# Splitting one weight unit in two halves, turning all of x earlier and adding unread transposes at the start of an encoder layer

## The chip, the cores and the metric

The kernel runs on one core of a Trainium2 chip. The metric is the device time of one execution in microseconds (us). Before the change it was run three times: 736.77 us is the median, the runs lie between 736.56 and 736.91 us. A separate, profiled execution gave the trace that is read below.

## The reference

One layer of an encoder over 512 tokens of 1024 channels, batch 1. What matters here is its beginning, in which a conditioning vector `c` modulates the normalised input and the result is multiplied by `w_in`:

```python
c_act = jax.nn.silu(c)
mod = (c_act @ w_mod[l] + b_mod[l])[:, None, :]
sh1, sc1, g1, sh2, sc2, g2 = jnp.split(mod, 6, axis=-1)
h = rms_norm(x) * (1.0 + sc1) + sh1
z = h @ w_in[l]
u_pool, q, k, v, g, r_f, r_b = jnp.split(z, split_at, axis=-1)
...
x = x + g1 * mix
h = rms_norm(x) * (1.0 + sc2) + sh2
x = x + g2 * moe_ffn(h, w_router, b_router, w1[l], w3[l], w2[l])
```

The first 512 columns of `z` are `u_pool`, the input of a pooling mixer; the others feed gated linear attention. `mix` is both mixers times `w_out`. The feed-forward part routes each token to 2 of 32 experts. All weights are float32, and `w1`, `w3`, `w2` of all experts are read once.

## The kernel before

The kernel is one program with an instruction stream written by hand for each engine and semaphores between them. It works on tiles of 128 partitions: the 1024 channels are 8 chunks (`KD`), the 512 tokens 4 tiles (`NT`).

**Weights** come as units of 2 MB, [128, 8, 512] floats, into nine slots: eight of `ring` and `mid`. `STREAM` gives each unit its slot, and the loop over `STREAM` (L468 to L473) is also the order in which SyncE (SP) issues them, all into one queue: m0, m2, u, m1, m3, qk, m4, v, g and so on. m0 to m3 are columns of `w_mod` (the shift in m0 and m1, the scale in m2 and m3, the first four of the eight chunks of channels in m0 and m2, the last four in m1 and m3); u, qk, v, g are columns of `w_in`. A unit of a reused slot waits until its old content is used up (`used_up`); qk follows m2 in slot 1, so it waits for the job "mr2", m3 follows m0 and waits for "mr0".

**PE's jobs** stand in `JOBS`, in order; job j writes PSUM bank j mod 8 and may start only when the job eight places before has been read out (`start`, `read_out`). At the start of the program:
- `x_transposed(k)` (L595), jobs xT0 to xT7: four 128x128 transposes turn chunk k of the normalised x; VectorE (DVE) copies the bank to `h_raw` (L1411).
- `mod_rows(i)` (L583), jobs mr0 to mr3: eight matmuls of 32x512 give a row of 512 modulation values from unit m_i, in four partial sums; ScalarE (ACT) copies the bank to `modr` (L1148).
- `mod_columns(b, i)` (L590): four matmuls of 128x1 turn those rows into columns; two of them make a job, mcol0 (rows 0 and 2) or mcol1 (rows 1 and 3). DVE adds the biases (L1419, L1420).
- `mixed(k)` on ACT (L1165) applies scale and shift to chunk k of `h_raw`; `high_and_low(k)` on DVE (L1434, L1435) splits the result into a rounded part `h_hi` and a rest `h_lo`.
- `high_parts` on ACT (L1161) and `low_weights` on DVE (L1430) split the weights in the same way, chunk by chunk, into `w_hi` and `w_lo`, four chunks deep (`DEPTH`).
- `product` (L631): per chunk k, four banks times three matmuls (hi·hi, hi·lo, lo·hi), 12 of 128x512. The product of u calls `h_part(k)` ahead of chunk k: ahead of k=1 it runs `mod_rows(1)`, ahead of k=2 `mod_columns(1)` and `mod_rows(3)`, ahead of k=3 `mod_columns(3)`. Chunks 4 to 7 of h need mcol1.

Each engine runs its stream in order, so the place of an instruction in the stream decides what stands behind its wait. ACT issues some DMAs in its stream too (`const_tmp` L1174, `wr` L1178).

After u come qk, v and g in the same way, the attention, `w_out`, the router, and then 16 pairs of experts. There SP issues one unit whenever a slot is used up (L481); the first units go in ahead, and four of the following ones as halves once PE is through with parts of the first pair. Ahead of the experts PE already has calls of `unread(n, b)` (L844): n transposes of the identity into a bank that nobody reads.

Of the kernel before, what the change touches and what calls it, by code (L numbers as in the profile page):

```python
# [33 lines left out]
P = 128  # L34
# [56 lines left out]
def constants():  # L91
# [20 lines left out]
    for w, (_, _, ed) in zip(WINDOWS, POOL_AT):  # L112
# [9 lines left out]
STATES = ((0, 0), (1, 0), (0, 1), (1, 1))  # L122
JOBS = ([f"xT{k}" for k in range(4)] + ["mr0", "xT4", "xT5", "mr2", "xT6", "mcol0", "xT7", "mr1", "mr3", "mcol1"]
        + [f"u{i}" for i in range(4)] + ["r", "q0", "q1", "k0", "k1"] + [f"gk{i}" for i in range(4)]
# [17 lines left out]
def arrival(name):  # L142
# [14 lines left out]
              + [f"hT{t}{hf}" for t in range(NT) for hf in range(2)] + ["lg"])  # L157
OUT_VECTOR = ([f"xT{k}" for k in range(7)] + ["mcol0", "xT7", "mcol1"]
              + [f"att{d}{h}" for d in range(2) for h in range(HEADS)]
# [8 lines left out]
def build(nc, A, out, g2_row, x1_row):  # L168
    ctx = ExitStack()
    with ctx:  # L170
# [168 lines left out]
        def sems(names):  # L339
# [22 lines left out]
            "rank_cols onehot_ready gathered turned xg_ready pt_psum pt_ready w_ready")  # L362
        a_half = sem("first_pair_half_done")
        a_done, sil_ready, hid_ready, t_done, hidt_ready = sems(
            "up_done sil_ready hid_ready hid_transposed hidt_ready")
# [97 lines left out]
        def _(sp):  # L463
# [4 lines left out]
            for name, slot in STREAM.items():  # L468
                if arrival(name) > 1:
                    used_up(sp, [n for n in NAMES if STREAM[n] == slot][arrival(name) - 2])  # L470
                elif slot == MIDDLE:
                    sp.wait_ge(job_done, JOB["xT7"] + 1)
                sp.dma_start(unit(slot, KD), pre_source(name)).then_inc(landed[slot], 16)  # L473

            def expert_unit(n, half=None):
# [84 lines left out]
        def _(pe):  # L560
# [26 lines left out]
            def mod_columns(b, i):  # L587
# [3 lines left out]
                return last  # L591

            def x_transposed(k, b):
                for t in range(NT):
                    last = nc.tensor.transpose(b[:, t * P:(t + 1) * P], xn[:, t, k * P:(k + 1) * P], ident)  # L595
                last.then_inc(job_done, 1)
# [6 lines left out]
            mod_rows(0)  # L603
            x_transposed(4, start("xT4"))
            x_transposed(5, start("xT5"))
            mod_rows(2)
            before_last = start("xT6")
            columns = start("mcol0")
            mod_columns(columns, 0)
            x_transposed(6, before_last)  # L610
            mod_columns(columns, 2).then_inc(job_done, 1)
            x_transposed(7, start("xT7"))
            later_rows = {i: start(f"mr{i}") for i in (1, 3)}
            later_columns = start("mcol1")

            def h_part(k):
# [218 lines left out]
            def h2_transposed(t):  # L835
                h2_tile(pe, t)
                for hf in range(2):
# [4 lines left out]
                    last.then_inc(job_done, 1)  # L842

            def unread(n, b):  # L844

                for _ in range(n):
                    nc.tensor.transpose(b[:, 0:P], ident, ident)

# [285 lines left out]
        def _(act):  # L1134
# [15 lines left out]
            def high_parts(c0, c1):  # L1150

                for c in range(c0, c1):
                    name = SPLIT[c // KD]
                    if c % KD == 0 or c == c0:
                        act.wait_ge(landed[STREAM[name]], 16 * arrival(name))
# [12 lines left out]
            mod_copy(0)  # L1168
            mod_copy(2)
            read_out(act, "mcol0")  # L1170
            for k in range(4):
                mixed(k)
                high_parts(k, k + 1)
            act.dma_start(ct, A["const_tmp"]).then_inc(tmp_in, 16)  # L1174
# [218 lines left out]
        def _(dve):  # L1393
# [18 lines left out]

            for k in range(7):
                raw_out(k)
# [22 lines left out]
            mod_cols(0)  # L1437
            for k in range(4):
                high_and_low(k)
                low_weights(k, k + 1)  # L1440
                if k == 0:
                    raw_out(7)
            low_weights(4, 6)
# [512 lines left out]
```

## Time and profile before

| | |
|---|---|
| median of 3 runs | 736.77 us |
| profiled execution, whole | 735.71 us |
| its span (first to last instruction) | 733.8 us |
| PE busy | 679.6 us, 93% |
| DVE busy | 343.6 us, 47% |
| ACT busy | 175.0 us, 24% |
| DMA, mean | 354 GB/s |
| chain that ended last | PE 77%, DMA 14%, DVE 5% |

The span leaves out 1.9 us of the profiled execution's own time. "Busy" is the sum of an engine's instructions. The chain that ended last is followed back from the last instruction to whatever released it; a stretch in it is work that sets the end. In a timeline, "[idle before <-releaser]" tells how long the engine had stood still and what it waited for; SPq and ACTq are DMA issues.

### The profile page before, as it was taken

The page shows a single profiled execution, that of the slowest core. Times are in us where ns is not written, and L with a number is a line of the kernel's source. Part 1 is how long each engine was busy: PE and PEld are TensorE (multiplying, and loading weights), DVE is VectorE, ACT ScalarE, POOL GpSimd, SP SyncE. Part 2 cuts the span into 40 slices and gives each one's busy share as a digit, 9 for nine tenths or more (in the row PEclk, how much of TensorE's full clock was granted, in tenths as well). Part 3 has the DMA queues.
Part 4 walks back from the last instruction along what each step waited for, and adds up shares of the span by engine and source line. Part 5 has one row for each costly group of instructions (what it writes and reads, how often), then busy time and mean ns, then how long its engine had stood idle before and what let it go on. Part 6 is the DMA issues. An engine that isn't in the chain of part 4 may idle for free.

```text
span 733.8 us, 8998 instructions
## 1 busy us (share of the span) xinstructions
PE 679.6 (93%) x3685; PEld 366.6 (50%) x3685; DVE 343.6 (47%) x628; ACT 175.0 (24%) x310; POOL 56.0 (8%) x55
## 2 busy tenths in 40 slices
PE   2799999999998899999999989779999999999893
PEld 2477787776877334344344344233443444443442
DVE  3554988798976323333333343132333333332236
ACT  4433467333342121011011021100210210210104
POOL 2006900100001000000000000000000000000000
PEclk9999999999999899999999999888999999999997
DMA  9997354755378799999999999999999999999962
GB/s 326 388 375 279 115 207 165 271 190 230 126 283 321 279 417 422 428 425 429 424 426 427 426 427 427 425 430 426 423 428 428 427 425 426 427 427 424 428 261 114
DMA packets 39642, 259.60 MB, mean 354 GB/s; under 512 B 4239, under 2 KB 4623, under 8 KB 26417
## 3 DMA queue, kind: packets, MB, share of 16 engines
q1 hardware_dynamic: 34992, 250.11, 83.3%
q0 software_dynamic: 2688, 4.88, 1.8%
q10 hardware_dynamic: 1920, 4.04, 1.5%
q8 instruction: 30, 0.49, 0.3%
q14 instruction: 12, 0.09, 0.0%
HBM read 259.39 MB, written 4.19 MB: 359 GB/s over the span
## 4 chain that ended last, share of the span: by engine, by line
PE 77%; DMA 14%; DVE 5%; SPq 1%; issue 1%; ACT 1%; DVEq 0%; POOLq 0%
PE bank L940 27%; PE bank L631 17%; PE bank L949 12%; DMA ring<-in_w 8%; PE bank L957 3%; DMA ring<-in_w_mod 3%; PE bank L958 3%; DMA xg_rows<-x_rows,keep 2%; PE bank L903 2%; PE bank L965 1%; DVE x L1725 1%; SPq L473 1%; PE bank L755 1%; PE bank L911 1%; PE bank L583 1%
## 5 line engine op out<-in xcount | busy, mean ns | idle before, releaser
L940 PE MATMUL bank<-ring,low 128*64 128x512 f32 x928 | 230.0, 603 | 5.6 <-DMA ring<-in_w 4.8
L940 PEld LDWEIGHTS bank<-ring,low 128*64 128x64 f32 x928 | 74.0, 139 | 124.3 <-issue 124.3
L1725 DVE TENSOR_TENSOR x<-x,bank 128x512 f32<-128x512 f32 x136 | 84.1, 682 | 78.2 <-PE bank L958 77.4
L949 PE MATMUL bank<-ring,low 128*64 128x512 f32 x432 | 113.3, 595 | 0.9 <-DVE x L1725 0.9
L949 PEld LDWEIGHTS bank<-ring,low 128*64 128x64 f32 x432 | 35.3, 137 | 66.1 <-issue 64.4
L1715 DVE SCALAR_TENSOR_TENSOR y_raw<-bank,keep,g2b 128x512 f32<-128x512 f32 x32 | 24.0, 751 | 87.4 <-PE bank L949 87.4
L1793 DVE TENSOR_TENSOR low<-low,bank 128x512 f32<-128x512 f32 x16 | 11.0, 688 | 106.9 <-PE bank L940 106.9
L957 PE MATMUL bank<-y_hi,slot_tok 128*128 128x512 f32 x128 | 53.5, 418 | 0.2 <-DVE y_lo L1720 0.2
L1354 ACT COPY low<-bank 128x512 f32<-128x512 f32 x16 | 9.4, 586 | 172.4 <-PE bank L911 172.4
L958 PE MATMUL bank<-y_lo,slot_tok 128*128 128x512 f32 x128 | 50.3, 393 | 0.0
L1892 POOL DMA_INDIRECT xg_rows<-x_rows,keep x17 | 16.9, 997 | 413.9 <-PE bank L903 359.9
L1364 ACT CAST y_hi<-y_raw 128x512 fp32r<-128x512 f32 x32 | 19.8, 618 | 106.2 <-DVE y_raw L1715 106.2
L940 PE MATMUL bank<-mid,low 128*64 128x512 f32 x96 | 42.5, 595 | 0.7 <-DMA ring<-in_w 0.7
L631 PE MATMUL bank<-h_hi,w_hi 128*128 128x512 f32 x96 | 39.2, 408 | 2.9 <-ACT w_hi L1161 2.8
L957 PEld LDWEIGHTS bank<-y_hi,slot_tok 128*128 128x128 f32 x128 | 24.0, 187 | 29.9 <-issue 25.2
L631 PE MATMUL bank<-h_hi,w_lo 128*128 128x512 f32 x96 | 38.0, 395 | 0.0
L631 PE MATMUL bank<-h_lo,w_hi 128*128 128x512 f32 x96 | 37.9, 395 | 0.0
L949 PE MATMUL bank<-mid,low 128*64 128x512 f32 x80 | 35.4, 595 | 0.0
L1430 DVE TENSOR_TENSOR w_lo<-ring,w_hi 128x512 fp32r<-128x512 f32 x32 | 25.1, 785 | 21.4 <-ACT w_hi L1161 21.4
L1720 DVE TENSOR_TENSOR y_lo<-y_raw,y_hi 128x512 fp32r<-128x512 f32 x32 | 22.2, 692 | 21.9 <-ACT y_hi L1364 21.9
L1352 ACT ACTIVATE low<-bank 128x512 f32<-128x512 f32 x16 | 9.6, 598 | 95.3 <-PE bank L940 95.3
L1161 ACT CAST w_hi<-ring 128x512 fp32r<-128x512 f32 x32 | 19.8, 618 | 36.1 <-PE bank L631 36.0
(249 smaller groups left out, 889.5 us busy)
## 6 DMA issues: line engine op xcount, KB each, us to landing
ring<-in_w SPq DMA_DIRECT2D x84, 2048.0 KB, 23.9
ring<-in_w_mod SPq DMA_DIRECT2D x11, 2048.0 KB, 12.6
mid<-in_w SPq DMA_DIRECT2D x11, 2048.0 KB, 23.0
ring<-in_w_in SPq DMA_DIRECT2D x4, 2048.0 KB, 22.7
ring<-in_w SPq DMA_DIRECT2D x8, 1024.0 KB, 8.3
ring<-in_w_out SPq DMA_DIRECT2D x2, 2048.0 KB, 10.3
x<-in_x SPq DMA_DIRECT2D x4, 512.0 KB, 6.4
mid<-in_w_mod SPq DMA_DIRECT2D x1, 2048.0 KB, 22.7
```

The lines of the kernel that those rows point to most:

```text
L631: last = mm(out_, lhs, rhs, start=k == 0 and n == 0, stop=stop and n == 2)
L940: last = mm(bk[e * CAP:(e + 1) * CAP, :], xb[:, k, e * CAP:(e + 1) * CAP], unit(n % SLOTS, KD)[:, k, :], start=k == 0, stop=k == KD - 1)
L949: last = mm(bk[e * CAP:(e + 1) * CAP, :], hid_t[:, k, e * CAP:(e + 1) * CAP], unit(n % SLOTS, KF)[:, k, hf * 512:(hf + 1) * 512], start=k ...
L957: mm(bk[:, :], slot_tok[:, buf, t * P:(t + 1) * P], hi[:, c], start=True, stop=False)
L958: return mm(bk[:, :], slot_tok[:, buf, t * P:(t + 1) * P], lo[:, c], start=False, stop=True)
L1161: nc.scalar.copy(w_hi[:, c % DEPTH, :], raw_chunk(c)).then_inc(w_hi_ready, 1)
L1364: nc.scalar.copy(y_hi[:, c], y_raw[:, c]).then_inc(yh_ready, 1)
L1430: v.tensor_tensor(lo, raw_chunk(c), hi.bitcast(F32), ALU.subtract).then_inc(w_lo_ready, 1)
L1715: return v.scalar_tensor_tensor(raw[:, c], (Y0, Y1)[hf][:, :], w_slot[:, buf:buf + 1], g2b[:, c], ALU.mult, ALU.mult)
L1720: return v.tensor_tensor(lo[:, c], raw[:, c], hi[:, c].bitcast(F32), ALU.subtract)
L1725: return v.tensor_tensor(acc[:, t, c], acc[:, t, c], bk[:, :], ALU.add)
L1892: return g_.indirect_dma_start(rows_[:, :], None, x1_row, bass.IndirectOffsetOnAxis(ap=row_of[:, buf:buf + 1], axis=0), bounds_check=S - 1 ...
```

## The change

Four edits, all in the first stretch of the program:

1. SP issues u as two halves of 1 MB (chunks 0 to 3, chunks 4 to 7). The first half keeps u's place, ahead of m1, and has a semaphore of its own, `u_begun`; the second is issued right behind m3. ACT's `high_parts` waits for `u_begun` for chunks 0 to 3 and for the old semaphore from chunk 4 on.
2. PE turns xT6 and xT7 right behind xT4 and xT5, and runs `mod_columns` of row 0 ahead of `mod_rows(2)`. The jobs are renumbered with it, so other banks are used.
3. PE runs 4 unread transposes behind `mod_rows(2)` and 14 behind the last `mod_columns` of mcol0. They write the bank of mr1 before it is begun. `unread` itself is only moved up in the file.
4. ACT casts chunk 0 of w_hi ahead of `mixed(0)` (and chunk k+1 ahead of `mixed(k+1)`); DVE computes `w_lo` of chunk k ahead of `high_and_low(k)`, and its copy of xT7 stands with the other seven.

```diff
-JOBS = ([f"xT{k}" for k in range(4)] + ["mr0", "xT4", "xT5", "mr2", "xT6", "mcol0", "xT7", "mr1", "mr3", "mcol1"]
+JOBS = ([f"xT{k}" for k in range(4)] + ["mr0", "xT4", "xT5", "xT6", "xT7", "mr2", "mcol0", "mr1", "mr3", "mcol1"]
...
+                if name == "u":
+                    sp.dma_start(unit(slot, KD)[:, 0:KD // 2, :], pre_source(name)[:, 0:KD // 2, :]).then_inc(u_begun, 16)
+                    continue
                 sp.dma_start(unit(slot, KD), pre_source(name)).then_inc(landed[slot], 16)
+                if name == "m3":
+                    second = slice(KD // 2, KD)
+                    sp.dma_start(unit(STREAM["u"], KD)[:, second, :], pre_source("u")[:, second, :]).then_inc(
+                        landed[STREAM["u"]], 16)
...
             mod_rows(0)
-            x_transposed(4, start("xT4"))
-            x_transposed(5, start("xT5"))
-            mod_rows(2)
-            before_last = start("xT6")
+            for k in range(4, KD):
+                x_transposed(k, start(f"xT{k}"))
+            second_rows = start("mr2")
             columns = start("mcol0")
-            mod_columns(columns, 0)
-            x_transposed(6, before_last)
-            mod_columns(columns, 2).then_inc(job_done, 1)
-            x_transposed(7, start("xT7"))
             later_rows = {i: start(f"mr{i}") for i in (1, 3)}
             later_columns = start("mcol1")
+            mod_columns(columns, 0)
+            mod_rows(2, second_rows)
+            unread(4, later_rows[1])
+            mod_columns(columns, 2).then_inc(job_done, 1)
+            unread(14, later_rows[1])
...
-                    if c % KD == 0 or c == c0:
+                    if c < KD // 2:
+                        act.wait_ge(u_begun, 16)
+                    elif c % KD == 0 or c == c0:
                         act.wait_ge(landed[STREAM[name]], 16 * arrival(name))
...
             mod_copy(2)
+            high_parts(0, 1)
             read_out(act, "mcol0")
-            for k in range(4):
+            for k in range(3):
                 mixed(k)
-                high_parts(k, k + 1)
+                high_parts(k + 1, k + 2)
+            mixed(3)
...
             for k in range(4):
+                low_weights(k, k + 1)
                 high_and_low(k)
-                low_weights(k, k + 1)
-                if k == 0:
-                    raw_out(7)
```

How the instructions stand on PE, before, from xT4 to the second set of column matmuls (L595 is a transpose of x, L583 a row matmul, L590 a column matmul):

```order
L595 MATMUL bank5<-keep_54,mid_51 128x128 x4
L595 MATMUL bank6<-keep_54,mid_51 128x128 x4
L583 MATMUL bank7<-ring_49,low_52 32x512 [waits landed1]
L583 MATMUL bank7<-ring_49,low_52 32x512 x7
L590 MATMUL bank1<-keep_54,ring_49 128x1 [waits out_scalar,out_vector]
L590 MATMUL bank1<-keep_54,ring_49 128x1 x3
L595 MATMUL bank0<-keep_54,mid_51 128x128 x4
L590 MATMUL bank1<-keep_54,ring_49 128x1 [waits out_scalar]
```

Here the turns of xT6 and xT7 stand behind the second rows, among and after the column matmuls. PE in the changed kernel, over the same place (there L608 is a transpose of x, L591 a row matmul, L598 a column matmul, L604 an unread transpose, L644 the product):

```order
L608 MATMUL bank<-keep,mid 128x128 x3
L598 MATMUL bank<-keep,ring 128x1 [waits out_scalar,out_vector]
L598 MATMUL bank<-keep,ring 128x1 x3
L591 MATMUL bank<-ring,low 32x512 [waits landed1]
L591 MATMUL bank<-ring,low 32x512 x7
L604 MATMUL bank<-keep 128x128 x4
L598 MATMUL bank<-keep,ring 128x1 [waits out_scalar]
L598 MATMUL bank<-keep,ring 128x1 x3
L604 MATMUL bank<-keep 128x128 x14
L644 MATMUL bank<-h_hi,w_hi 128x512 [waits h_parts,out_vector,w_lo_ready,w_hi_ready]
```

Between the second rows and the first matmul of u there is no useful transpose left; two more turns of x and one set of columns now stand ahead of the second rows.

SP's queue in the changed kernel, from the inputs to v and g (before, L473 issued u whole in its place and the row of L480 was not there):

```order
L468 DMA x1_50<-in_x 128x1024 x4
L477 DMA ring_49<-in_w_mod 128x8x512 x2
L475 DMA ring_49<-in_w_in 128x4x512
L477 DMA ring_49<-in_w_mod 128x8x512
L477 DMA ring_49<-in_w_mod 128x8x512 [waits job_done]
L480 DMA ring_49<-in_w_in 128x4x512
L477 DMA ring_49<-in_w_in 128x8x512 [waits job_done]
L477 DMA mid_51<-in_w_mod 128x8x512 [waits job_done]
L477 DMA ring_49<-in_w_in 128x8x512 [waits job_done] x2
```

m1 and m3 have 1 MB less ahead of them; behind the second half of u the queue has carried as much as before. L480's half stands behind m3's wait for the job "mr0".

ACT in the changed kernel, from the cast of chunk 3 to the copy of the fourth rows (L1171 is the cast to w_hi, L1175 `mixed`, L1156 the copy of rows, mr1 from bank 3 and mr3 from bank 4):

```order
L1171 CAST w_hi_62<-ring_49 128x512 [waits u_first_half_landed]
L1175 ACTIVATE h_raw_56<-h_raw_56,keep_54 128x512 [waits out_vector]
L1186 DMA ring_49<-in_const_tmp 128x954
L1156 COPY ring_49<-bank3 128x512 [waits job_done]
L1171 CAST w_hi_62<-ring_49 128x512 [waits chunk_used,landed2]
L1171 CAST w_hi_62<-ring_49 128x512 [waits chunk_used]
L1156 COPY ring_49<-bank4 128x512 [waits job_done]
```

The cast of a chunk has moved ahead of its `mixed`. The casts of chunks 4 and 5, which now wait for the second half of u, stand ahead of the copy of the fourth rows as before.

## Rows read from the trace of the kernel before

**Rows 1.** The page's first line and busy time of engines by stretch (us from the start).
```profile
span 733.8 us, 8998 instructions
...
core 0: us, PE busy (x) PEld busy (x) DVE busy (x) ACT busy (x) POOL busy (x), PEclk, DMA share, GB/s
...
47.60:134.70 87.10, 87.10 (x385) 67.07 (x386) 67.39 (x88) 44.07 (x75) 30.83 (x27) 1.00 0.58 203
...
254.50:632.00 377.50, 364.63 (x1814) 155.68 (x1812) 125.94 (x238) 55.82 (x97) 13.85 (x14) 0.98 1.01 426
```

**Rows 2.** Chain that ended last, 0 to 70 us: start, length, what.
```profile
11.84 21.31 DMA ring<-in_w_mod
...
33.28 1.92 PE bank L583 x16
35.20 2.95 PE bank L631 x12
...
40.79 2.97 PE bank L631 x12
...
47.59 11.17 PE bank L631 x48
```

**Rows 3.** Timeline of PE: start, busy, what, idle before.
```profile
19.18 1.10 PE L595 MATMUL bank<-keep,mid 128*128 128x128 f32 x8
21.16 1.92 PE L583 MATMUL bank<-ring,low 128*32 128x512 f32 x16 [0.88 <-DMA ring<-in_w_mod]
23.01 1.05 PE L590 MATMUL bank<-keep,ring 128*128 128x1 f32 x8
23.92 0.63 PE L595 MATMUL bank<-keep,mid 128*128 128x128 f32 x4
24.39 0.95 PE L590 MATMUL bank<-keep,ring 128*128 128x1 f32 x8
...
28.61 0.76 PE L631 MATMUL bank<-h_hi,w_hi 128*128 128x512 f32 x1 [2.77 <-ACT w_hi L1161]
```

**Rows 4.** Timeline of ACT and its DMA issues.
```profile
23.15 0.58 ACT L1148 COPY ring<-bank 128x512 f32<-128x512 f32 x1 [3.23 <-PE bank L583]
25.65 0.81 ACT L1165 ACTIVATE h_raw<-h_raw,keep 128x512 f32<-128x512 f32 x1 [1.92 <-DVE keep L1420]
26.55 0.62 ACT L1161 CAST w_hi<-ring 128x512 fp32r<-128x512 f32 x1
...
40.86 0.59 ACT L1148 COPY ring<-bank 128x512 f32<-128x512 f32 x1 [2.05 <-PE bank L583]
```

**Rows 5.** Timeline of DVE.
```profile
25.38 0.16 DVE L1419 TENSOR_TENSOR keep<-bank,keep 128x4 f32<-128x4 f32 x1
...
26.49 0.43 DVE L1434 CAST h_hi<-h_raw 128x512 fp32r<-128x512 f32 x1 [0.88 <-ACT h_raw L1165]
26.96 0.69 DVE L1435 TENSOR_TENSOR h_lo<-h_raw,h_hi 128x512 fp32r<-128x512 f32 x1
27.57 0.68 DVE L1430 TENSOR_TENSOR w_lo<-ring,w_hi 128x512 fp32r<-128x512 f32 x1
```

**Rows 6.** Busy time by stretch, as rows 1: PE's clock and the DMA rate.
```profile
21.20:28.60 7.40, 4.64 (x40) 2.98 (x41) 2.99 (x7) 3.44 (x6) 0.00 (x0) 0.99 1.05 388
...
28.60:31.80 3.20, 3.19 (x8) 2.52 (x9) 3.13 (x7) 2.25 (x4) 0.00 (x0) 0.50 1.05 392
...
225.70:232.60 6.90, 6.90 (x64) 6.69 (x63) 5.67 (x38) 0.46 (x2) 0.00 (x0) 1.00 0.98 368
...
243.80:250.00 6.20, 5.43 (x17) 2.73 (x19) 1.88 (x8) 1.17 (x2) 1.01 (x1) 0.50 0.84 309
```

**Rows 7.** Timeline of PE ahead of the experts.
```profile
225.66 6.96 PE L847 MATMUL bank<-keep 128*128 128x128 f32 x62
...
243.84 1.97 PE L903 MATMUL bank<-keep,xg_rows 128*128 128x128 f32 x8 [2.84 <-DMA xg_rows<-x_rows,keep]
```

**Rows 8.** Chain that ended last, from 320 us on.
```profile
632.34 28.79 DMA ring<-in_w
```

More of the change, by code:

```diff
@@ L157 @@
               + [f"hT{t}{hf}" for t in range(NT) for hf in range(2)] + ["lg"])
-OUT_VECTOR = ([f"xT{k}" for k in range(7)] + ["mcol0", "xT7", "mcol1"]
+OUT_VECTOR = ([f"xT{k}" for k in range(KD)] + ["mcol0", "mcol1"]
               + [f"att{d}{h}" for d in range(2) for h in range(HEADS)]
@@ L363, in build @@
         a_half = sem("first_pair_half_done")
+        u_begun = sem("u_first_half_landed")
         a_done, sil_ready, hid_ready, t_done, hidt_ready = sems(
@@ L591, in mod_columns, with unread @@
                 return last
+            def unread(n, b):
+                for _ in range(n):
+                    nc.tensor.transpose(b[:, 0:P], ident, ident)
             def x_transposed(k, b):
@@ L842, in h2_transposed @@
                     last.then_inc(job_done, 1)
-            def unread(n, b):
-                for _ in range(n):
-                    nc.tensor.transpose(b[:, 0:P], ident, ident)
             wo13_bank = bank[JOB["rk"] % 8]
@@ L1411, in raw_out @@
                 v.tensor_copy(h_raw[:, k, :], b[:, :]).then_inc(out_vector, 1)
-            for k in range(7):
+            for k in range(KD):
                 raw_out(k)
```

## The prediction

> **What bounds the kernel now.** Two views of stages come first. From 47.6 to 134.7 us PE is busy in all of the 87.10 us, with DVE busy for 67.39 and the DMA engines for a share of 0.58: there PE alone sets the pace, the others have room. From 254.5 to 632 us, among the experts, the DMA share is 1.01 at 426 GB/s with PE busy for 364.63 of 377.50 us [rows 1], and the chain of waits runs over weight transfers from 632.34 us on [rows 8]. So the expert part is a stream of weights at its limit, started by PE, and what comes before it is paced by PE. A us gained early is worth a us at the end only if it reaches the start of that stream.
>
> The change lies ahead of 47.6 us. There the chain of waits runs through the transfers until 33.15 us (11.84 + 21.31), then through PE: rows 1, 12 matmuls of u, columns, rows 3, and so on until chunk 4 of u at 47.59 us [rows 2]. In the timelines one sees two waits of PE: 0.88 us for m2 at 21.16, and 2.77 us before the first matmul of u at 28.61 [rows 3]. What ended the second is DVE's w_lo, 27.57 + 0.68 = 28.25 us, behind h_hi and h_lo [rows 5], behind ACT's `mixed(0)` and cast [rows 4]. After that wait PE runs at a granted clock of 0.50, that is 1.2 GHz, from 28.6 to 31.8 us, where it had 0.99 before [rows 6]. So chunk 0 of u and the wait for m1 behind it take 28.61 to 33.28, 4.67 us, where 12 such matmuls take 2.95 us at full clock [rows 2].
>
> **The first matmul of u.** Turns: 62 unread transposes took 6.96 us [rows 7], 0.112 us each, so 16 turns from 19.18 us end at 20.98; before, the 8 turns left PE to wait until 21.16 [rows 3]. The columns of row 0 take 23.92 − 23.01 = 0.91 us [rows 3], so the second rows begin at 21.89: 0.73 us later than m2 allows. ACT's copy of them moves from 23.15 to 23.88 and ends at 24.46 [rows 4]. The 4 unread transposes (0.45 us) lie inside that copy. From the second columns to DVE's bias step it is 25.38 − 24.39 = 0.99 us [rows 3, 5], so the bias step comes at 25.5 us: 0.1 later than now, because the two turns that stood between have moved ahead. `mixed(0)` follows at 25.75 instead of 25.65 [rows 4], h_hi and h_lo end at 27.75 instead of 26.96 + 0.69 = 27.65 [rows 5]. But w_lo no longer follows them. The first half of u lands one half unit behind m2: 1.05 MB at 388 GB/s [rows 6] is 2.7 us, so at 23.9; ACT casts chunk 0 right behind its copy, 24.46 to 25.08, and DVE makes w_lo between its bias step and h_hi, 25.8 to 26.5, while ACT is at `mixed(0)`. With the 0.36 us that lay between the last part and PE, u begins at 28.1 us instead of 28.61: **0.5 us**. DVE's copy of xT7 lies in its earlier wait and costs nothing; without that wait it would cost the 0.69 us of any of its copies.
>
> **The clock.** The 14 unread transposes take 1.6 us, from 25.45 to about 27.0, inside a wait that ends at 28.1. PE then stands still for 1.1 us instead of 2.77. No row shows this very wait with fillers. One bound is the row of 0.50 [rows 6]: the clock falls all the same. The other is full clock throughout. The nearest row is the 62 unread transposes between 225.7 and 232.6 us, when PE did nothing else and was granted 1.00 [rows 6, 7]; so I take full clock, 2.95 us for chunk 0, which ends at 31.05. Against the 4.67 us that chunk 0 and the wait behind it take now, that is **1.7 us** more.
>
> The Trainium skill says otherwise on this point: "TensorE: Matmul & The Clock Gate", section "Part 4: PE-mode transpose", holds that transpose mode does not count as PE-busy for the clock gate. By it the fillers would be worth nothing, and the sum would be that of the first rival below; the trace differs, with 1.00 granted through 62 of them.
>
> **m1.** It landed at 33.15 us [rows 2] and now has half a unit less ahead: 33.15 − 2.7 = 30.4. PE arrives at 31.05, so m1 no longer holds it. `mod_rows(1)` starts at 31.1 instead of 33.28 [rows 2]: **2.2 us earlier**, and that is the sum of the stretch.
>
> **What follows up to 47.6 us.** From 33.28 to 47.59 PE is in the chain all along, 14.3 us [rows 2], and I carry it over unchanged, to 45.4. Three things must be ready for that. m3 lands 5.4 us after m1, at 35.9; PE wants it behind chunk 1 and the columns, 35.20 + 2.95 + 0.91 − 2.2 = 36.9 [rows 2, 3]. The second half of u lands another 2.7 us later, at 38.6; ACT's casts of chunks 4 and 5 (0.62 each) and its copy of the fourth rows (0.59) [rows 4] end at 40.4. That copy is now later than the 40.86 − 2.2 = 38.7 that a plain shift would give, since it stands behind the casts. PE needs it when chunk 2 is through, 40.79 + 2.97 − 2.2 = 41.6 [rows 2]. So 1.2 us of room are left, and if this cover goes, the columns of the fourth rows are what is late next. SP's extra issue waits for nothing new, and behind the half the queue has carried the same bytes, so qk lands 5.4 us later, at 44.0, and PE wants it only when u is through, 47.59 + 11.17 − 2.2 = 56.6 [rows 2].
>
> **After that.** With PE without a pause up to 134.7 and DVE 20 us free [rows 1], I see nothing that gives the 2.2 us back. At the experts' start the clock is another matter: PE waits 2.84 us for gathered rows at 241.0 to 243.84 [rows 7] and is at 0.50 from 243.8 to 250, with 5.43 us busy [rows 6]. Whether the clock falls and rises at the same work when all comes 2.2 us earlier, no row tells. Bounds: such a stretch gone, 5.43 / 2 = 2.7 us gained, or one more of them, 2.7 lost. I take nothing, as the wait before it stays as long.
>
> **The sum** is 2.2 us off the profiled execution's own 735.71 us (span 733.8 [rows 1]), 733.5. That execution lies 1.06 us under the median of the runs, 736.77, and I take the same difference from the median: **734.6 us**. A difference from no change can be told from about 0.2% on, 1.5 us here.
>
> **The rivals.**
> 1. *The fillers do not hold the clock.* For it: it fell in the 2.77 us without matmuls [rows 3, 6], and 1.1 us of standing still is left. Against it: the 62. Then chunk 0 takes from 28.1 on what it takes now, 4.67 us, or up to 0.3 less, with a matmul or two more ahead of the fall: `mod_rows(1)` starts at 32.5 to 32.8, 0.5 to 0.8 us earlier than now. That is about 736.1 us, no change that could be told. Chance 0.13.
> 2. *Part of it is given back later*, at the experts' start by the clock or by the gather's wait, or in the chain of PE, DVE and ACT around the attention. For it: a stream at its limit [rows 1, 8] and a half-clock stretch [rows 6]. Against it: the stream starts on PE's work. 735.3 to 737 us. Chance 0.20, about 0.06 of it still faster by 0.2%, 0.02 slower.
> 3. *Slower: the second half of u comes late.* ACT's copy of the fourth rows stands behind the casts that wait for it. The half has only to fall behind qk and m4 in the transfers, two units or 10.8 us: 49.4, the copy ends at 51.2, where PE wants it at 43.76 even now: 7.5 us slower, 744.3 us. It costs from a landing after 39.7 on, takes all of the gain at 41.9, and makes the kernel slower by 0.2% from 43.4 on. Against it: m1 lands 33.15 − 21.16 = 12.0 us behind m2, the 10.8 us of two units and some for the table of constants that ACT issues meanwhile: the order of issue holds. Chance 0.05.
>
> **How the numbers follow.** The forecast has 0.62, the first two rivals 0.33, the third 0.05. Faster by over 0.2%: 0.62 and 0.06, 0.68. Slower by over 0.2%: 0.05 and 0.02, 0.07. Within: 0.25. The range goes down to 732.6, where most of the half-clock stretch at the experts' start goes too, and up to 736.4, which takes in the first rival and most of the second.
>
> **What would show it.** Right: the first matmul of u near 28.1 us, a granted clock of 1.00 from 26 to 34 us, `mod_rows(1)` near 31.1 with no DMA wait before it, ACT's fourth copy near 39.8 and no wait of PE ahead of the columns of the fourth rows, chunk 4 near 45.4, and PE's later marks (134.7, 243.84) 2.2 us earlier. Wrong: 0.50 in the row of 28 to 32 us; an idle PE in front of the columns; or a shift at 45 us that is gone at 254.

## The result, and the profile after

The changed kernel took 732.04 us (median of 11 runs, 729.68 to 734.72), the kernel before 736.02 us in the same comparison (11 runs, 734.2 to 736.91). The ratio is 0.9951, 95% interval 0.9936 to 0.9966: faster by 4.0 us where 2.2 us were forecast. The forecast of 734.6 us had the right sign, but the time lies under the low end of its range, 732.6. Two later comparisons of the same kernel gave 0.9945 (0.9924 to 0.9965) and 0.9971 (0.9956 to 0.9985). All 31 runs of the changed kernel have a median of 732.6 us, the 96 runs of the kernel before that went with the comparisons one of 736.0, so 3.4 us is the better figure for the gain; 732.6 is just the low end of the range. Single runs of one kernel lie 5 us and more apart.

The profiled execution of the changed kernel took 732.55 us, 3.2 us less than that of the kernel before. The head of its page:

```profile
span 730.0 us, 9036 instructions
...
PE 678.6 (93%) x3703; PEld 366.2 (50%) x3703; DVE 343.4 (47%) x628; ACT 174.7 (24%) x310; POOL 56.1 (8%) x55
...
PE 80%; DMA 10%; DVE 6%; ACT 2%; issue 1%; DVEq 0%; SPq 0%; POOLq 0%
```

The span is 3.8 us shorter [rows 1] (it leaves out 2.5 us of this execution, 1.9 before) and has 38 instructions more, 36 of them the two instructions that each unread transpose makes. Its timeline of PE from the turn of xT4 on (start, busy, what, idle before; L608 turns x, L598 makes columns, L591 rows, L604 is unread, L644 the product of u):

```profile
18.45 1.97 PE L608 MATMUL bank<-keep,mid 128*128 128x128 f32 x16
20.26 0.95 PE L598 MATMUL bank<-keep,ring 128*128 128x1 f32 x8
21.14 1.93 PE L591 MATMUL bank<-ring,low 128*32 128x512 f32 x16
22.99 0.66 PE L604 MATMUL bank<-keep 128*128 128x128 f32 x4
23.77 1.05 PE L598 MATMUL bank<-keep,ring 128*128 128x1 f32 x8
24.68 1.72 PE L604 MATMUL bank<-keep 128*128 128x128 f32 x14
27.38 0.47 PE L644 MATMUL bank<-h_hi,w_hi 128*128 128x512 f32 x1 [0.98 <-DVE h_lo L1447]
...
30.28 1.92 PE L591 MATMUL bank<-ring,low 128*32 128x512 f32 x16
```

The wait of 0.88 us for m2 is gone, the 2.77 us ahead of u have become 0.98, and now DVE's h_lo ends them, no longer w_lo [rows 3, 5]. The rows of m1 start at 30.28 instead of 33.28 us [rows 2]. Busy time by stretch shows the clock (third column from the end) there and at the experts' start:

```profile
26.00:28.00 2.00, 1.02 (x7) 0.73 (x6) 1.97 (x4) 2.00 (x4) 0.00 (x0) 1.00 1.05 387
28.00:30.00 2.00, 2.00 (x11) 1.61 (x9) 1.93 (x5) 1.62 (x3) 0.00 (x0) 1.00 1.05 393
...
242.00:246.00 4.00, 3.97 (x12) 1.25 (x14) 0.78 (x3) 0.00 (x0) 0.60 (x1) 0.57 0.95 403
246.00:250.00 4.00, 4.00 (x22) 1.36 (x20) 0.00 (x0) 0.00 (x0) 0.00 (x0) 1.00 0.53 157
```

The 0.50 of 28.6 to 31.8 us is gone [rows 6]. At the experts' start 0.57 over 4 us is 3.4 us at half clock (0.43 / 0.5 x 4). Before, the stretch was longer than the row of 243.8 to 250 us that the prediction read [rows 6]. The same view of the kernel before in finer steps:

```profile
243.00:244.00 1.00, 0.16 (x1) 0.16 (x2) 0.96 (x3) 0.00 (x0) 0.00 (x0) 0.76 0.00 0
244.00:250.00 6.00, 5.28 (x17) 2.57 (x19) 1.68 (x8) 1.17 (x2) 1.01 (x1) 0.50 0.87 319
250.00:251.00 1.00, 1.00 (x6) 0.40 (x4) 0.00 (x0) 0.00 (x0) 0.00 (x0) 0.83 0.67 262
```

That is half clock from about 243.5 to 250.3 us, 6.8 us. The timeline of ACT in the changed kernel shows when the second half of u was there:

```profile
23.61 0.62 ACT L1171 CAST w_hi<-ring 128x512 fp32r<-128x512 f32 x1
25.12 0.81 ACT L1175 ACTIVATE h_raw<-h_raw,keep 128x512 f32<-128x512 f32 x1 [0.89 <-DVE keep L1432]
...
38.59 0.62 ACT L1171 CAST w_hi<-ring 128x512 fp32r<-128x512 f32 x1 [5.73 <-DMA ring<-in_w_in]
39.11 0.62 ACT L1171 CAST w_hi<-ring 128x512 fp32r<-128x512 f32 x1
39.64 0.58 ACT L1156 COPY ring<-bank 128x512 f32<-128x512 f32 x1
```

The cast of chunk 4 waits for that half until 38.59, and the copy of the fourth rows ends at 40.22, ahead of PE's need. In the chain of waits the product of u follows without a gap worth a name:

```profile
27.38 2.96 PE bank L644 x12
30.35 1.85 PE bank L591 x16
...
44.63 11.13 PE bank L644 x48
```

Chunk 4 begins at 44.63 instead of 47.59 us [rows 2]: 2.96 us. PE's timeline ahead of the experts (L889 the router's flags, L911 the first turn of gathered rows, L948 the first 64 matmuls of the experts, L919 the first turn of h behind them):

```profile
230.27 0.40 PE L889 MATMUL bank<-flags 128*128 128x32 bf16 x10 [0.61 <-DVE flags L1671]
...
239.58 1.16 PE L911 MATMUL bank<-keep,xg_rows 128*128 128x128 f32 x8 [1.54 <-DMA xg_rows<-x_rows,keep]
242.03 15.65 PE L948 MATMUL bank<-ring,low 128*64 128x512 f32 x64 [1.29 <-DVE keep L1784]
258.47 0.75 PE L919 MATMUL bank<-keep,low 128*128 128x128 f32 x4 [0.79 <-DVE low L1803]
```

The same places in the kernel before (there L881, L940 and L911):

```profile
233.25 0.40 PE L881 MATMUL bank<-flags 128*128 128x32 bf16 x10 [0.61 <-DVE flags L1661]
...
246.54 15.82 PE L940 MATMUL bank<-ring,low 128*64 128x512 f32 x64 [0.72 <-issue]
263.14 0.75 PE L911 MATMUL bank<-keep,low 128*128 128x128 f32 x4 [0.78 <-DVE low L1793]
```

So 2.98 us are still there at the flags, and 4.67 at the turn of h: the gain of the front arrives whole, and 1.7 us come on top in between. At the end of the span 3.8 are left, and 3.2 in the whole time of the two executions.

### The profile page after: what moved, and what is told of

Same layout as the page of the kernel before. It is cut to its first block, busy times and chain, and to the rows that moved or that the text cites. A ratio compares the mean times of both kernels' runs of the same rounds, so it can differ in the third digit from the quotient of the medians.

```text
span 730.0 us, 9036 instructions
## 1 busy us (share of the span) xinstructions
PE 678.6 (93%) x3703; PEld 366.2 (50%) x3703; DVE 343.4 (47%) x628; ACT 174.7 (24%) x310; POOL 56.1 (8%) x55
## 4 chain that ended last, share of the span: by engine, by line
PE 80%; DMA 10%; DVE 6%; ACT 2%; issue 1%; DVEq 0%; SPq 0%; POOLq 0%
PE bank L948 27%; PE bank L644 18%; PE bank L957 13%; DMA ring<-in_w 8%; PE bank L965 4%; PE bank L966 3%; PE bank L911 2%; DMA xg_rows<-x_rows,keep 1%; PE bank L973 1%; PE bank L591 1%; DVE x L1735 1%; PE bank L768 1%; PE bank L919 1%; PE bank L608 1%; PE bank L746 1%
## 5 line engine op out<-in xcount | busy, mean ns | idle before, releaser
L948 PE MATMUL bank<-ring,low 128*64 128x512 f32 x928 | 229.7, 603 | 6.6 <-DMA ring<-in_w 5.3
L948 PEld LDWEIGHTS bank<-ring,low 128*64 128x64 f32 x928 | 73.4, 139 | 125.4 <-issue 124.0
L966 PE MATMUL bank<-y_lo,slot_tok 128*128 128x512 f32 x128 | 50.3, 393 | 0.0
L948 PE MATMUL bank<-mid,low 128*64 128x512 f32 x96 | 42.5, 595 | 0.7 <-DMA ring<-in_w 0.7
L644 PE MATMUL bank<-h_hi,w_hi 128*128 128x512 f32 x96 | 38.4, 400 | 1.1 <-DVE h_lo L1447 1.1
L644 PE MATMUL bank<-h_hi,w_lo 128*128 128x512 f32 x96 | 37.4, 390 | 0.0
L644 PE MATMUL bank<-h_lo,w_hi 128*128 128x512 f32 x96 | 37.4, 390 | 0.0
L1171 ACT CAST w_hi<-ring 128x512 fp32r<-128x512 f32 x32 | 19.7, 618 | 39.9 <-PE bank L644 34.1
## 6 DMA issues: line engine op xcount, KB each, us to landing
ring<-in_w_in SPq DMA_DIRECT2D x2, 1024.0 KB, 18.5
```

The lines of the kernel that those rows point to most:

```text
L644: last = mm(out_, lhs, rhs, start=k == 0 and n == 0, stop=stop and n == 2)
L948: last = mm(bk[e * CAP:(e + 1) * CAP, :], xb[:, k, e * CAP:(e + 1) * CAP], unit(n % SLOTS, KD)[:, k, :], start=k == 0, stop=k == KD - 1)
L966: return mm(bk[:, :], slot_tok[:, buf, t * P:(t + 1) * P], lo[:, c], start=False, stop=True)
L1171: nc.scalar.copy(w_hi[:, c % DEPTH, :], raw_chunk(c)).then_inc(w_hi_ready, 1)
```

## The experiments

Beside the whole times, four marks of each profiled execution tell where time goes: the first matmul of u, the rows of m1, chunk 4 of u, and the distance from the router's flags to the first turn of h, with the time at half clock in it.

**Without the fillers** (the changed kernel):

```diff
-            unread(4, later_rows[1])
...
-            unread(14, later_rows[1])
```

> The changed kernel without its 4 and 14 unread transposes; all else as changed. Theory A (the fillers hold the clock, the halves of u let the faster product of chunk 0 count): the first matmul of u stays near 27.4 us, but PE stands still from about 24.8 us on and the clock falls to 0.50 somewhere between 27 and 32 us, so the second set of modulation rows after it (m1) starts at 31.5 to 32.0 instead of 30.3 and chunk 4 of u at 45.8 to 46.3 instead of 44.6; the whole is 1.2 to 1.7 us slower than the changed kernel. Theory B (the fillers do nothing, the reordering and the halves carry the gain): the clock stays at 1.00 or falls with the fillers too, chunk 4 stays at 44.6 and the time at that of the changed kernel.

Measured 735.17 us, ratio 0.9989 (0.9970 to 1.0008). PE and its clock by stretch:

```profile
27.20 0.77 PE L642 MATMUL bank<-h_hi,w_hi 128*128 128x512 f32 x1 [2.56 <-DVE h_lo L1445]
...
31.59 1.92 PE L591 MATMUL bank<-ring,low 128*32 128x512 f32 x16
```

```profile
26.00:28.00 2.00, 0.80 (x2) 0.73 (x3) 1.93 (x5) 2.00 (x4) 0.00 (x0) 0.74 1.06 388
28.00:30.00 2.00, 2.00 (x6) 1.52 (x6) 1.97 (x4) 1.43 (x3) 0.00 (x0) 0.50 1.05 397
30.00:32.00 2.00, 2.00 (x11) 1.16 (x13) 1.91 (x4) 0.00 (x0) 0.00 (x0) 0.91 1.03 388
```

That is theory A at the marks: u begins as early, at 27.20, but at half clock; the rows of m1 start at 31.59 and chunk 4 at 45.94 us, 1.3 us later than with the fillers. From the first matmul of u to the rows of m1 it took 4.39 us, where it is 2.90 with the fillers. The whole time lost more than the 1.2 to 1.7 us of theory A, 2.6 us by the pooled median of the changed kernel, 732.6; at the experts' start this execution was at half clock for 6.8 us.

**u whole** (the changed kernel, with L477 alone for u in its old place, and the old wait in `high_parts`):

```diff
-                if name == "u":
-                    sp.dma_start(unit(slot, KD)[:, 0:KD // 2, :], pre_source(name)[:, 0:KD // 2, :]).then_inc(u_begun, 16)
-                    continue
...
-                if name == "m3":
-                    second = slice(KD // 2, KD)
-                    sp.dma_start(unit(STREAM["u"], KD)[:, second, :], pre_source("u")[:, second, :]).then_inc(
-                        landed[STREAM["u"]], 16)
```

> The changed kernel with u issued whole in its old place ahead of m1; all else as changed. Theory A: u lands near 26.5 us, and ACT's cast of chunk 0 now stands ahead of the scale and shift of chunk 0, so the first matmul of u starts at 28.8 to 29.3 us; m1 lands near 33 us, so its rows start at 33.2 and chunk 4 of u at 47.3 to 47.8: nothing is left of the gain at that mark, and the time is that of the kernel before, within 1 us. Theory B (the turns and the fillers carry the gain): chunk 4 at 45 to 46 and at least half of the gain is left.

Measured 735.33 us, ratio 0.9994 (0.9977 to 1.0012). First matmul of u at 28.91, rows of m1 at 33.01 after 1.14 us of waiting for the transfer, chunk 4 at 47.65: theory A in each mark. The clock stayed at 1.00, and PE was early and had to wait for m1. It stayed there although PE had stood still for 2.56 us ahead of u, as long as in the run without the fillers, where it fell:

```profile
28.91 0.47 PE L636 MATMUL bank<-h_hi,w_hi 128*128 128x512 f32 x1 [2.56 <-DVE h_lo L1437]
```

```profile
26.00:30.00 4.00, 1.44 (x9) 1.07 (x7) 3.12 (x6) 3.87 (x7) 0.00 (x0) 1.00 1.06 389
```

**The halves alone**, in the kernel before (the same added lines for SP and `high_parts`, nothing else).

> The kernel before with the halves of u alone; order of PE, ACT and DVE as before, no fillers. Theory A: the first matmul of u stays at 28.6 us (its last wait is DVE's, not the transfer's), the clock falls as before and chunk 0 takes 4.5 us, so the rows of m1 start at 33.0 to 33.1 although m1 lands near 30.4; chunk 4 at 47.3 to 47.5, the time within 0.5 us of the kernel before. Theory B (the wait for m1 was the bound): rows of m1 near 31, chunk 4 near 45.5 and 2 us faster.

Measured 734.30 us, ratio 0.9981 (0.9965 to 0.9997). First matmul of u at 28.16, half clock from 28.6 on, rows of m1 at 32.67, chunk 4 at 47.02: at the marks theory A, within 0.4 us, and PE came without a wait to an m1 that had landed earlier. The whole time is 1.4 us under the kernel before by the ratio, where 0.5 was expected. The marks do not show where the rest is from; they are those of one execution of 736.20 us, slower than the median.

**The fillers alone**, in the kernel before:

```diff
             later_columns = start("mcol1")
+            unread(20, later_rows[1])
```

> The kernel before with 20 unread transposes behind the last turn of x and nothing else. Theory A: they keep the clock at 1.00, chunk 0 of u runs 28.6 to 31.6 us, and then PE waits 1.5 us for m1 until 33.15: chunk 4 at 47.4 to 47.6, the time within 0.5 us of the kernel before. Theory B (the clock alone carries the gain): chunk 4 near 46 and 1.5 us faster.

Measured 737.33 us, ratio 1.0011 (0.9990 to 1.0031). PE's timeline and the clock by stretch:

```profile
27.87 0.47 PE L637 MATMUL bank<-h_hi,w_hi 128*128 128x512 f32 x1 [0.33 <-DVE w_lo L1431]
...
34.38 2.78 PE L583 MATMUL bank<-ring,low 128*32 128x512 f32 x16 [3.50 <-DMA ring<-in_w_mod]
```

```profile
35.00:37.00 2.00, 2.00 (x15) 0.18 (x4) 0.00 (x0) 0.00 (x0) 0.00 (x0) 0.58 1.06 388
37.00:39.00 2.00, 2.00 (x9) 1.58 (x6) 0.66 (x1) 1.10 (x2) 0.00 (x0) 0.57 1.04 384
```

Chunk 0 ran at full clock and ended near 30.8; then PE waited 3.50 us for m1, and behind that wait the clock fell. Chunk 4 came at 50.3 us, 2.7 us later than before, with m1 a good 1 us later than in the other executions. That is worse than either theory at the marks: in this execution the fillers alone only moved the idle time, and the half clock with it, to the next wait. It was the slowest of the twelve runs, 739.41 us, why m1 came late in it is not shown, and the whole time cannot be told from that of the kernel before.

So neither part alone has the gain: the halves leave chunk 0 slow, the fillers leave PE waiting for m1. The halves with the new order of turns and casts, but without fillers, had 1.4 to 1.7 us of it at chunk 4 (45.94 against 47.31 and 47.59 in two profiles of the kernel before). Halves and fillers in the old order were not run, so what the new order is worth by itself is not shown.

**The changed kernel again** (no edit), twice.

> The changed kernel once more, for a second profile and more runs. Theory A (two parts: about 2.2 us won by chunk 4 of u, and some 1.5 us more at the experts' start because the stretch at half clock is shorter there): chunk 4 again 2 to 3 us ahead of 47.6, the stretch at half clock near 240 to 246 us about 3.4 us long instead of 6.8, the time 3 to 4 us under the kernel before. Theory B (chance of single runs): the stretch at the experts' start is as long as before and the time about 2.2 us under the kernel before.

Measured 732.18 us, ratio 0.9945 (0.9924 to 0.9965); chunk 4 at 44.70, 3.4 us at half clock from 242.1 us on, 28.25 us from the flags to the turn of h. That is theory A.

> The changed kernel a third time, beside the next one. Theory A: chunk 4 at 44.6, from the router's flags to the first turn of h 26.5, 28.2 or 29.7 us, by whether the clock is at half for 0, 3.4 or 6.8 us there, and the profiled span 471 to 472 us behind that turn; time 732 to 733.

Measured 733.80 us, where 732 to 733 was expected, ratio 0.9971 (0.9956 to 0.9985). Chunk 4 came at 45.71 us, 1.1 later than expected, and the reason stands in PE's timeline:

```profile
27.27 0.47 PE L644 MATMUL bank<-h_hi,w_hi 128*128 128x512 f32 x1 [0.98 <-DVE h_lo L1447]
30.91 1.92 PE L591 MATMUL bank<-ring,low 128*32 128x512 f32 x16 [0.63 <-DMA ring<-in_w_mod]
...
36.99 1.92 PE L591 MATMUL bank<-ring,low 128*32 128x512 f32 x16 [0.43 <-DMA ring<-in_w_mod]
```

m1 and m3 landed later than in the first profile, where 30.28 and 35.90 passed without a wait. At the experts' start there was no half clock, and it was 26.51 us from the flags to the turn of h.

**The kernel before again** (no edit, one execution).

> The kernel before once more, for a second profile. Theory A (chunk 4 of u is held by the landing of m1 before, whatever PE's clock does ahead of it): rows of m1 at 33.0 to 33.4 us and chunk 4 at 47.4 to 47.7, even if the turn of xT4 starts earlier than 19.18. Theory B (PE's clock ahead of it sets the mark): chunk 4 moves with the turn of xT4.

It took 734.61 us. The turn of xT4 stood at 18.26 instead of 19.18, the first matmul of u at 27.54, but the rows of m1 waited 0.36 us for their transfer, until 32.22, and those of m3 0.69 us, until 38.60; chunk 4 at 47.31. The numbers of theory A are missed by up to 0.8 and 0.1 us, its point holds: a PE that is 1 us earlier gains 0.3, the transfers hold it. They were earlier too: m2 was there at 20.08 us, 1.08 before that of the first profile, so the whole queue had moved. The half clock at the experts' start lasted 3.4 us.

**The turns held back** (the changed kernel, xT4 0.8 us later):

```diff
-            for k in range(4, KD):
-                x_transposed(k, start(f"xT{k}"))
+            for k in range(4, KD):
+                b = start(f"xT{k}")
+                if k == 4:
+                    unread(7, b)
+                x_transposed(k, b)
```

> The changed kernel with 7 unread transposes (0.8 us) between the first rows and the turn of xT4, so that the turns start near 19.2 us as in the trace that the prediction was made from. Theory A (the prediction's chain is right, only its start was late by chance of the clock in the first rows): second rows near 21.9 instead of 21.15, first matmul of u at 28.0 to 28.2, rows of m1 at 31.0, chunk 4 at 45.3 to 45.5. Theory B (something else makes the chain shorter than predicted): first matmul of u below 27.7 and chunk 4 at 44.6 to 44.8.

Measured 733.76 us, ratio 0.9985 (0.9970 to 0.9999). PE's timeline:

```profile
19.57 1.91 PE L608 MATMUL bank<-keep,mid 128*128 128x128 f32 x16
...
22.20 1.92 PE L591 MATMUL bank<-ring,low 128*32 128x512 f32 x16
...
28.44 0.47 PE L647 MATMUL bank<-h_hi,w_hi 128*128 128x512 f32 x1 [0.98 <-DVE h_lo L1450]
...
31.37 1.92 PE L591 MATMUL bank<-ring,low 128*32 128x512 f32 x16
```

From the turn of xT4 to the first matmul of u it is 8.87 us, where the prediction had 28.1 − 19.18 = 8.92; chunk 4 at 45.72, 0.4 behind 45.3 as its start is. That is theory A.

**Delay behind u** (the changed kernel, 27 unread transposes ahead of the low-rank product):

```diff
                 b = start("r")
+                unread(27, b)
```

> The changed kernel with 27 unread transposes (3.0 us) behind the product of u, which give back at that place what was won before it. Theory A with a stretch that depends on when PE comes there: the router's flags at 233 us as in the kernel before, the half-clock stretch at the experts' start 6.8 us again, the time that of the kernel before (736 us) within 0.7. Theory C (the shorter stretch belongs to the changed kernel wherever its work lies): 1.5 us under the kernel before.

Measured 736.50 us, ratio 1.0003 (0.9985 to 1.0020): 3.1 us of filler take the whole gain away, the part from the experts' start too. The flags stand at 233.32, as in the kernel before. But this kernel's one profiled execution, 734.00 us and the second fastest of twelve, had no half clock at the experts' start, 26.48 us from the flags to the turn of h, where theory A wanted 6.8 us of it. The times speak for A, the one profile doesn't: the stretch differs between executions at the same place.

**Fillers in the wait for the gathered rows** (changed kernel twice, and the kernel before with 32):

```diff
-            unread(8, Y0)
+            unread(28, Y0)
             turn(0)
```

> The changed kernel with 28 instead of 8 unread transposes ahead of the first turn of gathered rows (2.2 us more of them in a wait of 1.5 to 2.8 us). Theory A (half clock at the experts' start costs time to the end): no half clock between 238 and 250 us, the first 64 matmuls of the experts take 14.0 to 14.3 us instead of 15.7, and the time falls by 0.8 to 1.6 us against the changed kernel. Theory D (the stream of weights hides it): the marks move and the time stays within 0.5 us.

> The changed kernel with 28 unread transposes ahead of the first turn of gathered rows, again. Theory A: no half clock at the experts' start, 26.5 us from the flags to the first turn of h, span 471 to 472 us behind it, time 0.4 to 1.2 us under the changed kernel. Theory D (the stream of weights hides it): the same time within 0.3 us.

> The kernel before with 32 instead of 8 unread transposes ahead of the first turn of gathered rows (2.7 us more of them in a wait of 2.84 us). Theory A: no half clock between 240 and 250 us, the first turn 1.1 us instead of 2.0 and the first 64 matmuls 14.0 to 14.3 us instead of 15.8, so 2.0 to 2.6 us are won there and the time falls by 1.5 to 2.6 us. Theory D (the stream of weights hides it): the time stays within 0.5 us.

The changed kernel with them took 731.38 us, ratio to the kernel before 0.9940 (0.9919 to 0.9962), and the second time 732.13 us, 0.9947 (0.9928 to 0.9966), each time below the plain changed kernel of the same comparison (0.9945 and 0.9971), but with intervals that overlap. The kernel before with them took 734.81 us, 0.9983 (0.9964 to 1.0001): 1.3 us, less than the 1.5 to 2.6 of theory A. The timeline of the first:

```profile
237.07 3.23 PE L604 MATMUL bank<-keep 128*128 128x128 f32 x28
240.14 1.04 PE L911 MATMUL bank<-keep,xg_rows 128*128 128x128 f32 x8
242.10 13.95 PE L948 MATMUL bank<-ring,low 128*64 128x512 f32 x64 [0.93 <-DVE keep L1784]
256.85 0.75 PE L919 MATMUL bank<-keep,low 128*128 128x128 f32 x4 [0.79 <-DVE low L1803]
```

In all three no half clock was left there: the first 64 matmuls took 13.95 us instead of 15.65, and from the flags to the turn of h it is 26.5 to 26.9 us. In the kernel before 3.0 us were won at the turn of h against its first profile, but of these only 1.0 are left between the whole times of the two executions: 0.5 were lost behind that mark, and 1.5 outside the span, which leaves out 3.4 us of this execution and 1.9 of the first.

The marks of the twelve executions and of the two above, in us (the last column is the span less the turn of h):

| kernel | xT4 | first of u | rows m1 | chunk 4 | flags | half clock | flags to h | turn of h | rest |
|---|---|---|---|---|---|---|---|---|---|
| before | 19.18 | 28.61 | 33.28 | 47.59 | 233.25 | 6.8 | 29.89 | 263.14 | 470.7 |
| before again | 18.26 | 27.54 | 32.22 | 47.31 | 233.00 | 3.4 | 28.77 | 261.77 | 470.9 |
| before, gather filled | 18.08 | 27.84 | 33.15 | 47.45 | 233.23 | 0 | 26.87 | 260.10 | 471.2 |
| halves alone | 18.88 | 28.16 | 32.67 | 47.02 | 232.76 | 6.8 | 29.69 | 262.45 | 472.0 |
| fillers alone | 19.01 | 27.87 | 34.38 | 50.30 | 235.90 | 6.8 | 29.51 | 265.41 | 471.9 |
| u whole | 18.39 | 28.91 | 33.01 | 47.65 | 233.41 | 3.4 | 28.18 | 261.59 | 470.8 |
| no fillers | 18.28 | 27.20 | 31.59 | 45.94 | 231.71 | 6.8 | 29.68 | 261.39 | 470.9 |
| changed | 18.45 | 27.38 | 30.28 | 44.63 | 230.27 | 3.4 | 28.20 | 258.47 | 471.5 |
| changed, 2nd | 18.50 | 27.43 | 30.34 | 44.70 | 230.38 | 3.4 | 28.25 | 258.63 | 471.3 |
| changed, 3rd | 18.34 | 27.27 | 30.91 | 45.71 | 231.39 | 0 | 26.51 | 257.90 | 470.9 |
| turns held back | 19.57 | 28.44 | 31.37 | 45.72 | 231.40 | 3.4 | 27.94 | 259.34 | 470.9 |
| delay behind u | 18.46 | 27.39 | 30.28 | 44.64 | 233.32 | 0 | 26.48 | 259.80 | 472.4 |
| gather filled | 17.89 | 26.82 | 29.76 | 44.58 | 230.37 | 0 | 26.48 | 256.85 | 472.2 |
| gather filled, 2nd | 17.60 | 26.93 | 29.84 | 45.48 | 231.17 | 0 | 26.50 | 257.67 | 473.4 |

The last column is nearly the same everywhere, 470.7 to 473.4, while the turn of h moves by 8.6 us: when PE is through with the first 64 matmuls, the end is settled but for a few us. The column "flags to h" falls into three groups, near 26.5, 28.2 and 29.7 us, by 0, 3.4 or 6.8 us of half clock.

The few us of the last column go along with half clock further on. The second execution with the gather filled shows most of it:

```profile
425.00:435.00 10.00, 10.00 (x42) 3.17 (x40) 2.75 (x4) 1.24 (x2) 0.00 (x0) 0.84 1.00 420
455.00:505.00 50.00, 39.26 (x148) 16.55 (x146) 14.32 (x23) 4.80 (x8) 0.99 (x1) 0.80 1.01 425
685.00:705.00 20.00, 17.81 (x73) 6.82 (x73) 3.57 (x6) 1.22 (x2) 0.00 (x0) 0.91 0.91 385
```

By the same view the seven executions with 17 us of half clock between 425 and 705 us have 470.7 to 471.5 in the last column, the two with 20 us 470.9 and 471.2, the three with 24 us 471.9 to 472.2, and the two with 27 us 472.4 and 473.4. The three plain changed ones have 17 us, the two with the gather filled 24 and 27, and 0.7 to 2.5 us more in that column: a part of what these fillers win may be lost again later. That the half clock makes the difference is not shown.

## Why the prediction was too small

**Right, by its own steps.** The fillers hold the clock: in all nine profiles with the fillers ahead of u it is 1.00 from 26 to 34 us, in all five without them it falls to 0.50 there. Chunk 0 takes 2.9 us. m1 is there by 30.3 (30.4 was forecast), m3 by 35.9 (35.9), the second half of u at 38.6 (38.6), the copy of the fourth rows ends at 40.2 (40.4), and PE does not wait for it. qk and what follows cost nothing, and all that is won at chunk 4 is still there at the flags. The Trainium skill's rule in "TensorE: Matmul & The Clock Gate", section "Part 4: PE-mode transpose", that transposes do not count as busy for the clock in the same way, does not hold for this kernel's float32 transposes: with 18 of them the granted clock is 1.00 from 26 to 32 us, without them 0.50 for 3.4 us of it. The third rival (the second half of u late) did not occur, nor did the first.

**Mis-sized: the start of the chain.** That "the second rows begin at 21.89" rests on the turn of xT4 at 19.18 us. That is one execution's number: the same instructions, with nothing changed ahead of them, put it at 17.6 to 19.0 us in the others, mainly since the first turns and rows run slower in some executions than in others (the first rows took 2.76 us there, 1.92 to 2.94 elsewhere). In three profiles of the changed kernel it was 18.3 to 18.5, the second rows began at 21.14 in the first, with no wait for m2, and u at 27.4 instead of 28.1. The chain itself was right, as the run with the turns held back shows. In the kernel before an early turn of xT4 is worth little, since m1 and m3 hold chunk 4 at 47.3 to 47.6. So PE's chain, which was summed, was the later of two nearly equal bounds by chance of one execution; the transfers, which moved by a half unit, 2.7 us, are the other, and in the third profile of the changed kernel they were the later. The gain at chunk 4 is 2.96 us in the first pair of profiles, 1.6 to 3.0 over all pairs of the kernel before with the changed one, against 2.2 forecast.

**Missed: the experts' start.** "I take nothing, as the wait before it stays as long" was wrong: the stretch at half clock there was 3.4 us in two profiles of the changed kernel and none in the third, against 6.8 and 3.4 in two of the kernel before, worth 1.7 us of PE for each 3.4. And since what PE does until the first turn of h settles most of the end, it goes into the time. The wait for the gathered rows did not stay as long either: 1.54 to 2.27 us now, 2.84 and 2.67 before. Nor does its length settle the stretch: 1.89 us of waiting were followed by 3.4 us of half clock with u whole and by none with the delay behind u, 1.80 us by 6.8 with the fillers alone. The prediction had a bound for it, 2.7 us either way, of which its range took in 2.0. The bound was too small as well: from the flags to the turn of h the first profile before took 29.89 us, and executions without half clock there 26.5 to 26.9, so 3.0 to 3.4 us were at stake.

**The base.** 0.75 us of the 2.6 by which 734.6 lies above 732.04 is the base: three runs with a median of 736.77 stood for a kernel whose 96 runs have 736.0. That is chance, as the early turn of xT4 is.

**What stays open** is how the 3.4 us divide between the two places. With the gather filled in both kernels, so that no profile shows half clock there, the ratio of their ratios, 0.9940 / 0.9983 = 0.9957, is still 3.2 us, which would leave little to the experts' start; with the second time, 0.9947, it is 2.6. The delay behind u cost 4.3 us against the plain changed kernel of the same comparison (736.50 and 732.18), 3.6 by the ratios against all its runs; with 3.1 us of filler in it, that leaves 0.5 to 1.2 us for the experts' start. All runs have their mean granted clock on record, and an estimate from it, 2 x (1 - clock) x span, gives the time at half clock of a whole run: 38.4 us on average in 86 runs of the kernel before and 30.4 in the 31 of the changed one, so 8.0 us less, of which the stretch at chunk 0 is 3.4 in the first pair of profiles. With the gather filled it is 34.7 in the kernel before, but 30.5 and 30.9 in the changed kernel, no less than without: on average, filling the wait there took no half clock out of the run. The intervals of single comparisons are 1.1 us and more to each side, and a profile is one execution of many. Why the halves alone were 1.4 us faster with 0.3 to 0.6 us at the marks is not settled either.

**A version that may beat both** is the changed kernel with 20 more unread transposes ahead of the first turn of gathered rows: 731.38 and 732.13 us, 3.9 to 4.4 us under the kernel before by the ratios. That it beats the changed kernel is not shown: its lead, 0.7 us by the pooled medians (731.9 of 14 runs, 732.6 of 31), is not clear of the noise of one comparison.

## What to carry to other kernels

Where a chain of PE and a chain of transfers meet within a us of each other, sum both and forecast the later one for the kernel before and after; one trace shows only which of them was later that time. An idle PE can cost twice, as the wait and as half clock behind it, though the same wait does not cost it in every execution. So a filler is worth little where the work behind it has to wait again: here fillers alone won nothing at chunk 4, halves alone 0.3 to 0.6 us, and halves with the new order 1.4 to 1.7, where all together won 1.6 to 3.0. And a shift of the whole program moves PE's later waits as well; where one of them is followed by a stretch at half clock, take its full length and its absence into the range.

## What the runs showed of the hardware

The first turns and rows ran at different speeds in executions of the same instructions: from the first rows to the turn of xT4 it took 2.69 us in the first profile before, 2.26 and 1.98 in two of the changed kernel. The 16 turns ahead of them took 3.67 us in these three, where 16 turns behind them take 1.97 in the changed kernel; the clock column reads 1.00 all the while. Stretches at half clock where PE had waited for the gathered rows were 3.4 or 6.8 us long or absent, and the length of the wait did not decide which. Unread float32 transposes held the clock: 18 or 20 of them ahead of u in nine profiles, 28 or 32 ahead of the gathered rows in three. The landing of m1, with the same transfers ahead of it, moved by up to 1 us between executions of one kernel (33.15 and 32.22 us in two of the kernel before), at 387 GB/s from 12 to 28 us in both; m2 moved with it (21.16 and 20.08). With 20 unread transposes and nothing else in the kernel before it came at 34.38 us in the one profile, where the rows of m1 began at 33.28 at the latest otherwise with u whole; the cause is not shown.
